# Raw float32 weights for all products with a core's own tokens, own tiles ahead of the slots

### What is the reference?

```python
def project(xn, w_in, pos):
    p = xn @ w_in                       # queries, keys and values of both attentions
    ...
qa, ka, va, qb, kb, vb = project(rmsnorm(hp, g_attn[l]), w_in[l], pos_p)
oa = swa_prompt(qa, ka, va, a_sinks[l])
ob = rmsnorm(diff_prompt(qb, kb, vb, lam), g_subln[l]) * (1.0 - lam_init)
hp = hp + jnp.concatenate([oa, ob], axis=-1) @ w_out[l]
mk, mv = mem_kv(mem_prompt, g_mem[l], w_xkv[l])
hp = hp + cross_attn(rmsnorm(hp, g_cross[l]), mk, mv, w_xq[l], w_xo[l])
hp = hp + sq_relu_mlp(rmsnorm(hp, g_mlp[l]), w_up[l], w_down[l])
...
y_prompt = rmsnorm(hp, g_final)
```

### What was edited?

Every product whose moving operand is a core's own tokens reads the raw float32 weights and unsplit tokens: one matmul of 144 columns for each contraction step in place of two. Units that only own tokens use are no longer split. The five input units that slots use as well are still split; their low part is written over the raw weights after the second own tile of the unit. Six own tiles are computed before the first slot, held in PSUM until the token norm is known. Results leave PSUM in one VectorE operation instead of a copy on ScalarE and an addition on VectorE (scaling on GpSimd falls away); the gain of the first norm is multiplied into the tokens. The first unit comes from a contiguous array of its own, the others are loaded in a new order, and there is one more buffer for raw weights.

```diff
-    add("hi", 0, 0); add("lo", 0, 0); add("hi", 0, 1); add("lo", 0, 1)
-    add("x_slot", 1)
-    own(0)
-    add("x_slot", 2)
-    own(1)
-    add("hi", 1, 0); add("lo", 1, 0); add("hi", 1, 1); add("lo", 1, 1)
...
-    slot(0, 1, False)
-    add("sum_own"); add("diag", "own")
-    slot(0, 2, False)
-    own(2)
...
+    add("hi", 0, 0); add("hi", 0, 1)
+    own(0)
+    add("sum_own")
+    own(1)
+    add("diag", "own")
+    add("x_slot", 1)
+    add("lo", 0, 0); add("lo", 0, 1)
+    own(2)
+    add("hi", 1, 0); add("hi", 1, 1)
+    own(3)
+    add("rb", "own", 0)
+    add("x_sum", 1)
+    add("x_slot", 2)
+    own(4)
+    add("lo", 1, 0); add("lo", 1, 1)
+    add("x_sum", 2)
+    own(5)
+    slot(0, 1)
...
-    add("x_gain")
...
-    own(4); own(5)
-    slot(U_KVA, 1)
...
+SPLIT = [0, 1, U_KVA, U_VB, U_VB + 1, *range(U_MK, U_OUT), U_MV0, *range(U_MV1, U_XO)]
...
+        if u < N_IN:
+            after.setdefault(at["own", 2 * u + 1], []).extend((("lo", u, 0), ("lo", u, 1)))
...
-        act_a = sb("act_a", [P, KD, 2, OWN], F32R)
...
-        act_b = over("act_b", b_at, [P, KD, 2, OWN], F32R)
+        act_a = sb("act_a", [P, KD, OWN])
+        act_b = sb("act_b", [P, KD, OWN])
...
-                def tile_products(out, u, col, act, k, row_tile, first, final):
-
-                    weights(u, k)
-                    cs = slice(col, col + P)
-                    mm(out[:, 0:2 * OWN], w_hi(u)[:, k, cs], act[:, row_tile, :, :].rearrange("p s t -> p (s t)"), first,
-                       False)
-                    return mm(out[:, 0:OWN], w_lo(u)[:, k, cs], act[:, row_tile, 0, :], False, final)
+                def tile_product(out, u, col, act, k, first, final):
+
+                    raw_weights(u, k)
+                    return mm(out[:, 0:OWN], w_raw[RAW[u][0]][:, k, col:col + P], act, first, final)
...
-                        copy(halves[:, i % HALVES, :], bank(x)[:, OWN:2 * OWN]).then_inc(s_half, 1)
...
+                    V.tensor_tensor(projected[:, t % RING, :], bank(("own", t))[:, 0:OWN],
+                                    rstd_q if U_QA <= t // 2 < U_VB else rstd, ALU.mult).then_inc(s_dve_free, 1)
...
-                            V.tensor_tensor(half, ps, half, ALU.add).then_inc(s_dve_free, 1)
...
+                            V.tensor_tensor(h[:, t, :], ps, h[:, t, :], ALU.add).then_inc(s_dve_free, 1)
...
-                    G.tensor_tensor(projected[:, t % 4, :], halves[:, HALF["own", t] % HALVES, :], rstd_q if q else rstd,
-                                    ALU.mult).then_inc(s_proj, 1)
```

More of the change, by code:

```diff
@@ L106, in slot_out @@
             later(KEYS_LATER, "kt", u, n)
-    slot(0, 1, False)
-    add("sum_own"); add("diag", "own")
-    slot(0, 2, False)
+    add("setup")
+    add("x_own")
+    add("hi", 0, 0); add("hi", 0, 1)
[5 more added lines that the diff above has]
+    add("lo", 0, 0); add("lo", 0, 1)
     own(2)
-    add("rb", "own", 0); add("x_sum", 1); add("consts"); slot_out(0, 1)
-    add("x_slot", 3); add("x_sum", 2); slot_out(0, 2)
+    add("hi", 1, 0); add("hi", 1, 1)
     own(3)
+    add("rb", "own", 0)
[6 more added lines that the diff above has]
+    slot(0, 1)
+    add("hi", 2, 0); add("hi", 2, 1)
+    slot(0, 2)
+    add("lo", 2, 0); add("lo", 2, 1)
+    add("x_slot", 3); add("x_sum", 3)
     slot(1, 1)
     slot(1, 2)
-    add("x_slot", 4); add("x_sum", 3)
+    add("consts")
+    add("x_slot", 4); add("x_sum", 4)
+    slot(U_KVA, 1)
     slot(0, 3)
-    add("x_slot", 5); add("x_sum", 4)
+    add("x_slot", 5)
     slot(1, 3)
-    add("x_gain")
     for n in range(4, SLOTS + 1):
@@ L128, in schedule @@
         slot(1, n)
-    own(4); own(5)
-    slot(U_KVA, 1)
     for t in range(2 * U_QA, 2 * U_VB):
         own(t)
-    fill = [("own", 14), ("own", 15), *(("slot", U_VB, n) for n in range(1, SLOTS + 1)),
-            ("own", 16), ("own", 17), *(("slot", U_VB + 1, n) for n in range(1, SLOTS + 1))]
+    fill = [*(("own", t) for t in range(14, 18)), *(("slot", U_VB, n) for n in range(1, SLOTS + 1)),
+            *(("slot", U_VB + 1, n) for n in range(1, SLOTS + 1))]
     then = {3: [("load", "ck_diff")], 4: [("load", "mem")], 5: [("load", "cv_diff")],
@@ L286, with slots_of @@
         LAST[unit_of(_x)] = _n
-def slots_of(times, first_slots):
+def slots_of(times, first_slots, units):
     at = {x: n for n, x in enumerate(PLAN)}
-    used, found = {}, []
-    for u in range(U_END):
+    used, found = {}, {}
+    for u in units:
         choices = []
@@ L296, in slots_of @@
             for start, last_unit in spans:
-                if u > last_unit or u < len(first_slots) and (start is not None or first_slots[u] != slot):
+                if u > last_unit or u < N_IN and (start is not None or first_slots[u] != slot):
                     continue
@@ L304, in slots_of @@
         used[slot] = LAST[u]
-        found.append((slot, PLAN[free] if free >= 0 else None))
+        found[u] = (slot, PLAN[free] if free >= 0 else None)
     return found
-RAW, HI = slots_of(RAW_TIMES, FIRST_RAW), slots_of(HI_TIMES, FIRST_HI)
+RAW, HI = slots_of(RAW_TIMES, FIRST_RAW, range(U_END)), slots_of(HI_TIMES, FIRST_HI, SPLIT)
 RAW_SLOTS = len(RAW_TIMES)
@@ L330, in with_splits @@
     after, before = {}, -1
-    arrived = {2: 28.0, 3: 44.0, 7: 48.0}
-    for u in range(2, U_END):
-        free, hi_free = (-1 if x[u][1] is None else at[x[u][1]] for x in (RAW, HI))
+    for u in range(U_KVA + 1, U_END):
+        free = -1 if RAW[u][1] is None else at[RAW[u][1]]
         if free >= 0:
             after.setdefault(free, []).append(("load", u))
-        if u >= U_DOWN:
+        if u not in SPLIT:
             continue
+        hi_free = -1 if HI[u][1] is None else at[HI[u][1]]
         first = long_steps.index(FIRST[u])
         lowest = max(before + 1, next(p for p, n in enumerate(long_steps) if n >= max(free, hi_free)))
-        ready = max(clock[free] + LOAD_TIME if free >= 0 else arrived[u], clock[long_steps[max(before, 0)]] + SPLIT_TIME)
+        ready = max(clock[free] + LOAD_TIME, clock[long_steps[max(before, 0)]] + SPLIT_TIME)
         wanted = next(p for p, n in enumerate(long_steps) if clock[n] >= ready)
         p = min(max(lowest, min(wanted, first - 4)), first - 1)
-        for late, step in ((0, ("hi", u, 0)), (1, ("hi", u, 1)), (1, ("lo", u, 0)), (2, ("lo", u, 1))):
-            after.setdefault(long_steps[min(p + late, max(p, first - 2))], []).append(step)
+        after.setdefault(long_steps[p], []).append(("hi", u, 0))
+        after.setdefault(long_steps[min(p + 1, max(p, first - 2))], []).append(("hi", u, 1))
+        if u < N_IN:
+            after.setdefault(at["own", 2 * u + 1], []).extend((("lo", u, 0), ("lo", u, 1)))
+        else:
+            after.setdefault(long_steps[min(p + 1, max(p, first - 2))], []).append(("lo", u, 0))
+            after.setdefault(long_steps[min(p + 2, max(p, first - 2))], []).append(("lo", u, 1))
         before = p
@@ L356, in released_by @@
     kind = x[0]
-    if kind in ("own", "perm", "st", "mk", "o_sum", "rb", "ns", "AVswa", "AVss", "AVx", "AVsx"):
+    if kind in ("own", "perm", "st", "mk", "o_sum", "rb", "ns"):
         return "dve"
@@ L363, in released_by, with waiting @@
     return "act"
+def waiting(kind, mean):
+    return [x for x in STEPS[:STEPS.index(mean)] if x[:len(kind)] == kind]
+EARLY = {("rb", "own", 0): waiting(("own",), ("rb", "own", 0)), ("rb", "out", 0): waiting(("st", "xq"), ("rb", "out", 0))}
+EARLY_ONES = [x for xs in EARLY.values() for x in xs]
 RELEASE, _count = {}, {"act": 0, "dve": 0}
@@ L419 @@
     TABLE_WIDTH += _w
-HALVES = 3
+RING = 6
 Y_PARTS = 4
@@ L551, in build @@
         scaled = over("scaled", x_at + 18432, [P, 2, OWN])
-        y = over("y", b_at, [P, KD, OWN])
-        hid_sum = over("hid_sum", x_at + 36864, [P, 2, OWN])
-        raw_at += [p_at, p_at + 8192, t_at, t_at + 8192, kt_at, kt_at + 8192]
+        y = over("y", x_at + 20736, [P, KD, OWN])
+        raw_at += [p_at, p_at + 8192, t_at, t_at + 8192, kt_at, kt_at + 8192, last_raw_at]
         hi_at += [v_at, v_at + 8192, x_at + 40960]
@@ L622, in build @@
         SUM_OF = {"o": ("o_sum",), **{n: ("ns", n) for n in ("out", "xo", "down")}}
-        HALF_HI = index(lambda x: x[0] == "hi" and x[1])
-        HALF_LO = index(lambda x: x[0] == "lo" and x[1])
+        HALF_HI = index(lambda x: x[0] == "hi")
+        HALF_LO = index(lambda x: x[0] == "lo")
         HALF_LO_POOL = index(lambda x: x[0] == "lo" and not gained(x[1]))
@@ L787, in turn, with raw_weights @@
                     return nc.tensor.transpose(out, src, ident[0:n, 0:n])
+                def raw_weights(u, k):
+                    if u == 0:
+                        once(("first", k * FIRST_PARTS // KD), s_first[k * FIRST_PARTS // KD], 16)
+                    else:
+                        once(("raw", u), s_w[RAW[u][0]], 16 * slot_turn(u))
                 def weights(u, k):
                     half = k // (KD // 2)
[L792 to L797, removed]
+                    if k % (KD // 2) == 0:
```

(124 more changed lines are left out.)

168 lines of the change are left out of this document (49 added, 119 removed).

### Where does the old version spend its time?

The page is one execution under the profiler, slowest core; times in us unless marked ns, Lnnn a source line. Parts: engine busy times, 40 slices in busy tenths (PEclk is TensorE's granted clock), DMA queues, the critical chain, the costliest instruction groups (busy, mean ns, idle before and its releaser), DMA issues.

```text
span 450.1 us, 9846 instructions; the slowest of 8 cores (443.9 to 450.1 us)
## 1 busy us (share of the span) xinstructions
PE 432.4 (96%) x3351; PEld 411.7 (91%) x3351; DVE 235.1 (52%) x457; ACT 201.4 (45%) x412; POOL 140.0 (31%) x179
## 2 busy tenths in 40 slices
PE   6898999999999999899999999999899999999993
PEld 6898999988778699899999998999899999999992
DVE  2656875595434540472779654459599972001102
ACT  3744744554434441574255745546666641001100
POOL 0037536861000110052445592215544530000000
PEclk9799999999999999996999999999899999999997
DMA  6996865450000009997469553459998778874001
GB/s 163 309 245 197 265 196 192 175 189 1 1 1 1 1 1 273 327 293 234 181 198 275 194 189 108 173 181 303 331 333 277 280 272 267 262 258 154 1 0 53
DMA packets 16527, 82.76 MB, mean 184 GB/s; under 512 B 2912, under 2 KB 4592, under 8 KB 8160
## 3 DMA queue, kind: packets, MB, share of 16 engines
q1 hardware_dynamic: 16480, 82.15, 56.1%
HBM read 80.55 MB, written 1.70 MB: 183 GB/s over the span
## 4 chain that ended last, share of the span: by engine, by line
PE 84%; DMA 6%; DVE 3%; issue 3%; ACT 2%; SPq 0%; POOL 0%; DVEq 0%; POOLq 0%; ACTq 0%
PE banks L783 81%; PE banks L787 2%; DMA x_rows<-in_x_rows 2%; DMA cv_swa<-in_cv_swa 2%; DMA w_raw<-in_w 2%; DVE w_lo L1324 1%; ACT w_hi L1064 1%; DVE halves L1366 1%; DVE h L1370 0%; ACT halves L1064 0%; DVE y L1534 0%; ACT x_rows L1069 0%; DVE act_a L1292 0%; SPq L708 0%; POOLq L676 0%
## 5 line engine op out<-in xcount | busy, mean ns | idle before, releaser
L783 PE MATMUL banks<-act_a,w_hi 128*128 128x288 f32 x400 | 104.3, 351 | 5.0 <-DVE w_lo L1324 3.8
L783 PE MATMUL banks<-act_a,w_lo 128*128 128x144 f32 x400 | 93.5, 234 | 0.0
L1620 POOL TENSOR_TENSOR w_lo<-w_raw,w_hi 128x256 fp32r<-128x256 f32 x80 | 73.7, 927 | 62.3 <-ACT w_hi L1064 62.2
L1330 DVE TENSOR_TENSOR w_lo<-w_raw,w_hi 128x768 fp32r<-128x768 f32 x80 | 86.1, 1088 | 7.0 <-ACT w_hi L1064 4.9
L1064 ACT ACTIVATE w_hi<-w_raw 128x1024 fp32r<-128x1024 f32 x80 | 83.2, 1050 | 7.2 <-DMA w_raw<-in_w 4.6
L783 PEld LDWEIGHTS banks<-act_a,w_hi 128*128 128x128 f32 x400 | 78.1, 195 | 7.5 <-issue 7.2
L783 PEld LDWEIGHTS banks<-act_a,w_lo 128*128 128x128 f32 x400 | 79.1, 198 | 0.1
L783 PE MATMUL banks<-w_hi,x_hi 128*128 128x256 f32 x232 | 67.8, 292 | 0.0
L783 PE MATMUL banks<-w_lo,x_hi 128*128 128x256 f32 x232 | 65.6, 283 | 0.0
L783 PE MATMUL banks<-w_hi,x_lo 128*128 128x256 f32 x232 | 65.5, 282 | 0.0
L783 PE MATMUL banks<-hidden,w_raw 128*128 128x144 f32 x512 | 62.9, 286 | 0.0
(11 more groups left out here) (218 smaller groups left out, 696.3 us busy)
## 6 DMA issues: line engine op xcount, KB each, us to landing
w_raw<-in_w SPq DMA_DIRECT2D x59, 1024.0 KB, 6.3
x_rows<-in_x_rows SPq DMA_DIRECT2D x8, 512.0 KB, 8.5
x_raw<-in_x_slots SPq DMA_DIRECT2D x7, 512.0 KB, 9.9
w_raw<-in_w SPq DMA_DIRECT2D x4, 256.0 KB, 8.4
w_raw<-in_w SPq DMA_DIRECT2D x2, 512.0 KB, 10.9
ck_diff<-in_ck_diff SPq DMA_DIRECT2D x1, 1024.0 KB, 6.8
xm_raw<-in_mem SPq DMA_DIRECT2D x1, 1024.0 KB, 10.2
cv_diff<-in_cv_diff SPq DMA_DIRECT2D x1, 1024.0 KB, 11.2
```

The source lines that it names most:

```text
L783: return nc.tensor.matmul(out, lhs, rhs, start=start, stop=stop, skip_group_check=True)
L1330: last = V.tensor_tensor(lo[:, ks], raw[:, ks], hi[:, ks], ALU.subtract)
L1620: G.tensor_tensor(w_lo(u)[:, ks], w_raw[RAW[u][0]][:, ks], w_hi(u)[:, ks].bitcast(F32), ALU.subtract).then_inc(s_wlo_pool, 1)
```

### How long did it take before?

| | before |
|---|---|
| time, median of 3 runs | 456.07 us (453.5 to 457.61) |
| the profiled execution: its time, its span | 452.11 us, 450.1 us |
| TensorE matmul busy (PE) | 432.4 us, 96% |
| TensorE weight load busy (PEld) | 411.7 us, 91% |
| VectorE (DVE) | 235.1 us, 52% |
| ScalarE (ACT) | 201.4 us, 45% |
| GpSimd (POOL) | 140.0 us, 31% |
| moved by DMA | 82.76 MB, mean 184 GB/s |
| chain that ended last | PE 84%, DMA 6%, DVE 3%, issue 3%, ACT 2% |

### What was predicted before the run?

TensorE was taken to bound the kernel. Gains of 1 + 2 + 0.9 + 1 us of idle time and 1 us of clock, less 1 us for new waits, gave about 5 us: 451 us, range 444 to 457.

### Did it help?

Run time went up by 1.6%.

| | before | after |
|---|---|---|
| ratio after/before | | 1.0164, 95% interval 1.0096 to 1.0231 |
| times | 455.14 us, median of 6 | 460.46 and 464.44 us (undisturbed runs) |
| TensorE busy on core 1, span | 432.4 us of 450.1 | 433.8 us of 459.1 |
| VectorE, ScalarE, GpSimd busy on core 1 | 235.1, 201.4, 140.0 us | 139.6, 129.0, 55.0 us |

The kernel became 1.6% slower.

What follows compares the result with a forecast made beforehand.

Steps and rivals of the forecast that it cites:

- One raw float32 product costs what a pair of split ones did: Input, output, query, cross and up projections: 592 pairs cost the same raw, 0.246 us each, about 146 us; no gain there.
- 0.9 us of idle time goes at the change to the query tiles: Change to the query tiles: TensorE's 0.9 us wait there, put down to splitting ahead of the products, goes away.
- About 1 us of idle time goes in the output stage: Output stage: of 1.2 us of TensorE idle time put down to splitting, about 1 us is won.
- 1 + 2 us of idle time go at the start, and 1 us of lower clock: First 12 us: 1 us of splitting; next two stretches: 2 us idle; 12 to 24 us: 1 us of clock.
- Less 1 us for new waits: Whole kernel: 1 us taken off the summed gain for waits that the change itself brings.
- The rival: Start, 12 to 24 us: queues 0.99 full, three weight units precede slot products; 461 us; chance 0.14 of over 1% slower.

### Why was the prediction wrong?

**The main cause.** The changed kernel is slower because operations came to stand in front of what TensorE waits for. The largest part is the low split of the second value unit, 3.25 us of VectorE ahead of a row maximum: the attention of the prompt went from 80.2 to 85.2 us on every undisturbed core, 3.4 us idle and 1.7 us of lower clock behind it. With that split alone put later, the stretch took 80.5 us and the kernel 453.2 us, 1.0005 of the kernel before. Another part is the wait for a store of the memory values, now ahead of the release of the first PSUM bank: the up projection took up to 69.8 us on half of the undisturbed cores, against at most 67.0 before, and those cores were the slowest. With that wait alone taken away it took 63.9 us on all cores and the kernel 456.4 us, ratio 1.0061. On one chip, and with four own tiles ahead of the slots in both, undoing these two waits took the kernel from 458.2 to 449.0 us, from 1.0135 to 0.9927 of the kernel before. The third part is the start, up to the end of the key units' slots: 78.6 us against 74.7 (medians of the undisturbed cores). No edit won it back.

The prediction was 451 us, about 5 us less than before. Its steps, one by one:

- *One raw float32 product costs what a pair of split ones did.* Right. One raw product took 0.248 us and one pair 0.246 (the rows of the pairs are of the cross projection, which starts at 295.1 us, and not of the output projection); the down projection took 62.9 us in both, the stretch from the output projection to the sample's cross scores 47.0 us in both, and the cross projection 15.7 us after 15.8.
- *0.9 us of idle time goes at the change to the query tiles.* Right: the stretch from the slots to the first score went from 23.4 to 22.3 us.
- *About 1 us of idle time goes in the output stage.* Right in the mechanism, wrong in the place: the 1.2 us were waits for the low part of the tokens in the up projection, and they are gone. With the store out of the way the up projection gained 1.6 us or more; in the changed kernel the new wait took it back on half of the cores.
- *1 + 2 us of idle time go at the start, and 1 us of lower clock.* This step failed too; four of the sum's five microseconds were to come from it. The idle time of core 1 in the first 38 us rose from 6.6 to 10.0 us, and the lower clock cost it some 2 us more than before (an estimate: 0.07 of 48 us lost at 38 to 86 us, 0.10 of 12 us won at 12 to 24 us). Of the 1.4 us idle at 24 to 38 us before, 1.2 us was a wait for the slots' keys from GpSimd (`slot_k`) and no splitting. Now the own tiles come earlier and wait for the second and third unit's loads; on VectorE the low splits and the own tiles' results stand behind operations that wait for a slot to arrive.
- *Less 1 us for new waits.* This is the step that failed most, a term mis-sized: new waits cost 5 us in the attention, and TensorE stood still for 0.6 to 4.0 us in the up projection. Both came from where an operation stands in VectorE's order, and the sum had looked only at work that goes away.
- *The rival: 461 us, because TensorE waits at the low clock for three units that come before the first slot product.* Its time is close to the measured one, and its waits are there (4.2 us on core 1), but they are not the main cause: with only four own tiles ahead of the slots the start took 76.5 us against 77.0 with six, and the kernel with that edit alone stayed at 1.0135.

That the kernel with both waits undone and four own tiles ahead took 449.0 us, near the 451 predicted, is luck: the start, which was to give four of the five microseconds, took 76.8 us there against 74.7 before (medians), and 2.4 us of the gain came in the up projection (63.9 against 66.3).

Open: how much each wait of the start is worth. The traces show TensorE waiting there for the second unit's load, for the low split of the first unit and for the slots' low parts; none of these was taken away by itself.

### What carries over to other kernels?

Work taken off helping engines is worth only what the bottleneck waited for; here VectorE lost 95 us of busy time and the kernel became slower. When an operand is overwritten in place, a new reader moves the overwriting, and all that stands behind it in that engine's order moves with it: write down for each moved operation which operation of a waiting engine now comes after it, and which wait for a transfer now comes before it. When two operations out of PSUM become one, look which waits of the second one now stand ahead of the release of the bank.

### What was not expected of the hardware?

After the 3.4 us of idle time in the attention TensorE fell to the lower level for a while (0.57 of the clock over the next 4 us on core 0, and 0.98 from 98 to 190 us on each of the six undisturbed cores); so the wait cost half as much again as its own length. At the start of core 1 a wait of 2.6 us was followed by 0.50 from 38 to 42 us. But a wait of 2.9 us for the store on core 0, in the kernel whose second low split alone was put later, was followed by no loss (1.00 from 325 to 335 us).

A store that moved only 128 KB (32 rows of 1,024 float32 numbers) took 14.3 us before and 15.0 us after from issue to landing on core 1, while weights filled the queues to 0.87 and 0.89 (11.5 and 12.2 us on core 0). Its small size bought nothing there: the loads of 1 MB that core 1 issued from 300 to 345 us after took 6.4 to 16.3 us, median 13.3.
